# Route 0's early numbers from a corner, a split end, narrow diagonals and a later second key tile

## The chip, the cores and the metric

The kernel runs on the eight cores of one Trainium2 chip, two dies of four cores. Each core computes 64 of the 512 tokens, and nothing is exchanged. The metric is device time in microseconds of the slowest core.

## The reference

One block of a transformer: differential attention and latent attention side by side, gated and merged, then an expert layer (PEER). What matters here is the query and key projection at its head and the expert layer at its end:

```python
    h = rms_norm(x, attn_norm[l])
    proj = jnp.einsum('bsd,dc->bsc', h, w_in[l])          # ka, qa, ... are columns of it
    ...
    w = p[:, :, 0] - lam * p[:, :, 1]                     # differential attention
    ...
def peer(h, w_query, sub_keys, u_table, v_table):
    q = jnp.einsum('bsd,dp->bsp', h, w_query).reshape(b, s, PEER_HEADS, 2, PEER_HALF)
    scores = jnp.einsum('bshcp,hcnp->bshcn', q, sub_keys).astype(jnp.float32)
    s1, i1 = lax.top_k(scores[..., 0, :], PEER_TOPK)      # 16 of 128 keys
    s2, i2 = lax.top_k(scores[..., 1, :], PEER_TOPK)
    cand = (s1[..., :, None] + s2[..., None, :]).reshape(b, s, PEER_HEADS, PEER_TOPK * PEER_TOPK)
    cidx = (i1[..., :, None] * PEER_N_KEYS + i2[..., None, :]).reshape(...)
    top, pos = lax.top_k(cand, PEER_TOPK)                 # 16 of 256 sums
    eidx = jnp.take_along_axis(cidx, pos, axis=-1)
    gate = jax.nn.softmax(top, axis=-1).astype(h.dtype)
    ...
        u = jnp.take(u_table, ib, axis=0)
        a = jax.nn.gelu(jnp.einsum('btd,bthkd->bthk', hb, u), approximate=False)
        vsel = jnp.take(v_table, ib, axis=0)
        return jnp.einsum('bthk,bthkd->btd', gb * a, vsel)
```

The model width is 1024, 8 expert heads choose 16 experts each out of 16384.

## The kernel before

Raw Bass, with an order written out by hand for each engine and semaphores between them. Each engine's queue runs in the order of the program text, and a wait holds all that stands behind it.

**Start.** SyncE loads the first key tile in halves, x in five pieces (`X_PIECES`: chunks 0, 1, 2 to 3, 4 to 5, 6 to 7), and the second key tile behind piece 1. ScalarE rounds each chunk of x and each weight tile (`x_hi`, `w_hi`, helper `copy`, L849), VectorE makes the rest that rounding left (`x_lo` L1184, `w_lo` L1104). `first_key_products` (L478) then makes three products of 512 columns per chunk and tile, for two tiles of eight chunks, tile 1 three steps behind tile 0. POOL sums the squares of x (L410, L412) once all `x_lo` are made. Slot 0 of the ring holds x; qa1 is loaded into it behind that sum. TensorE goes on with a product of ones with the sum (`sum_mm`, L568), the query products qa0 and qa1 (`halves`, L443) and the key tiles 2 to 7 (L463).

**Differential weights.** `diagonal_of` multiplies a twin identity (two identities of 64 side by side) by the inverse sums, 128 x 128, and `turn_probs` (L550) uses it as the right side of four products per head; only the first 64 columns of each result are read.

**Expert layer.** TensorE makes query products for four head pairs (`query`, k = 0 to 3), turns them (L789) and scores them (L802). On 128 partitions lie 64 tokens of two heads, so there are 4 rounds of 16 experts, 64 units. `route(k)` on VectorE finds the 16 best of each key list in five steps (`top16`: max, index, replace, max, index), sums the 256 pairs, finds the 16 best of these, and writes expert numbers to `chosen` (`numbers_of`, a chain of seven instructions that ends at L1379). In round 0 the very best expert gets its number first (`best_numbered`, L1397), numbers 1 to 7 come behind the first max and index over the 256 sums, and 8 to 15 at the end. Routes 0 and 1 run ahead of the loop, routes 2 and 3 ahead of units 8 and 22 (`ROUTED_AT`), and `gates_of` of the rounds behind dots 0, 3, 11 and 25 (`GATED_AT`).

POOL gathers 128 rows of 8 KB for each unit (U and V of one expert per partition, L429) into eight places (`DEEP`), gather i once unit i - 8 is summed. For each unit VectorE makes the dot with U (L1436), ScalarE the gelu (L1088) and a scaled identity (L849), and TensorE adds the scaled V to bank 7 (L839, two products of 512 columns, four records). At the end VectorE adds x2 (L1441) and SyncE stores 256 KB (L394).

```python
                if i >= DEEP:
                    pool.wait_ge(summed, i - DEEP + 1)
                ...
                dve.wait_ge(rows_in[i % DEEP], 16 * (i // DEEP + 1))
```

## Time and profile before

| | |
|---|---|
| median of 3 runs | 435.15 us (434.63 to 435.64) |
| the profiled execution | 436.27 us |
| its span on the slowest core (7) | 434.2 us |
| spans of all cores | 428.0 to 434.2 us |
| granted TensorE clock, mean by core | 0.798 to 0.810 |
| TensorE busy | 332.1 us, 76% |
| VectorE busy | 208.8 us, 48% |
| ScalarE busy | 145.6 us, 34% |
| GpSimd busy | 81.8 us, 19% |
| moved by DMA | 125.06 MB, mean 288 GB/s |
| chain that ended last | PE 52%, DMA 29%, DVE 11%, issue 3%, ACT 3% |

The page also draws the span in 40 slices, a digit for the tenths in which an engine was busy. Times count from the span's first instruction. Engines are PE (TensorE), PEld (its weight loads), DVE (VectorE), ACT (ScalarE), POOL (GpSimd) and SP (SyncE); SPq is SyncE's issue of a DMA. A timeline row gives start, duration, engine, line, operation, out<-in with partitions x elements, the count, and in brackets how long the engine had been idle and what ended that. A float32 product shows as several records. A window's row gives the stretch, then its length and the busy time of PE, PEld, DVE, ACT and POOL with counts, then the granted clock (1.00 is 2.4 GHz, 0.50 is 1.2 GHz), the DMA share and GB/s.

### The profile page before, as it was taken

To read this page: it belongs to the slowest core of one execution; us is meant where nothing else is said; L and a number is where in the kernel's file an instruction comes from. 1 tells how busy PE (TensorE), PEld (TensorE's weight loads), DVE (VectorE), ACT (ScalarE), POOL (GpSimd) and SP (SyncE) were. 2 spreads that over 40 slices of the span, in tenths; PEclk is the share of its full clock that TensorE was granted. 3 is DMA by queue.
4 is the path that set the end of the run, shared out by engine and by line. 5 is a ranking of instruction groups with operands and counts; after the bars stand their busy time and mean duration, and the time that the engine had idled before them with its cause. 6 is when DMAs were issued, how large, how long until landed. Compare 5 with 4: busy or idle time off the path is not lost.

```text
span 434.2 us, 4377 instructions; the slowest of 8 cores (428.0 to 434.2 us)
## 1 busy us (share of the span) xinstructions
PE 332.1 (76%) x1550; PEld 162.4 (37%) x1550; DVE 208.8 (48%) x449; ACT 145.6 (34%) x331; POOL 81.8 (19%) x89
## 2 busy tenths in 40 slices
PE   1599999999999999999976652855266666666665
PEld 0477676777555477666643210200010101010100
DVE  2518433231687760012278699546953443434343
ACT  3533543443559652150211424311421212121211
POOL 0099000000000000000015060523052323232200
PEclk9999999999999999989997896755585555555556
DMA  7993899947392796999928999999999999999993
GB/s 164 275 345 136 276 286 279 386 160 285 117 338 127 254 328 242 341 337 297 326 106 254 309 337 344 345 341 341 346 338 309 343 343 348 341 346 340 335 330 126
DMA packets 15960, 125.06 MB, mean 288 GB/s; under 512 B 1823, under 2 KB 1951, under 8 KB 4292
## 3 DMA queue, kind: packets, MB, share of 16 engines
q0 software_dynamic: 9504, 68.16, 46.7%
q1 hardware_dynamic: 5996, 55.39, 37.7%
q10 hardware_dynamic: 440, 1.24, 1.0%
q8 instruction: 12, 0.20, 0.2%
q14 instruction: 8, 0.07, 0.1%
HBM read 124.52 MB, written 0.27 MB: 287 GB/s over the span
## 4 chain that ended last, share of the span: by engine, by line
PE 52%; DMA 29%; DVE 11%; issue 3%; ACT 3%; SPq 1%; POOL 0%; POOLq 0%; DVEq 0%; ACTq 0%
DMA ring<-in_experts,chosen 26%; PE wide_bank L443 15%; PE wide_bank L463 12%; PE wide_bank L839 4%; DVE region_c L1436 4%; PE wide_bank L688 3%; PE wide_bank L470 3%; PE wide_bank L478 3%; DMA ring<-in_xT 3%; PE wide_bank L514 2%; PE wide_bank L696 2%; PE wide_bank L536 1%; PE wide_bank L550 1%; PE wide_bank L534 1%; PE wide_bank L529 1%
## 5 line engine op out<-in xcount | busy, mean ns | idle before, releaser
L839 PE MATMUL wide_bank<-ring,region_c 128*64 128x512 f32 x256 | 111.3, 983 | 76.4 <-ACT region_c L849 75.8
L1436 DVE CUSTOM_DVE_ANT_0 region_c<-ring,wide_bank 128x1024 f32<-128x1024 f32 x64 | 78.1, 1221 | 82.5 <-DMA ring<-in_experts,chosen 80.8
L429 POOL DMA_INDIRECT ring<-in_experts,chosen x64 | 60.2, 940 | 304.6 <-DVE chosen L1397 177.6
L839 PEld LDWEIGHTS wide_bank<-ring,region_c 128*64 128x64 f32 x256 | 19.3, 194 | 167.2 <-ACT region_c L849 157.1
L1088 ACT ACTIVATE region_b<-region_b,small 128x1 f32<-128x1 f32 x64 | 18.8, 293 | 135.3 <-DVE region_b L1436 134.6
L463 PE MATMUL wide_bank<-x_part,w_part 128*128 128x512 f32 x216 | 51.9, 396 | 0.0
L463 PEld LDWEIGHTS wide_bank<-x_part,w_part 128*128 128x128 f32 x216 | 39.9, 188 | 10.8 <-issue 2.8
L1104 DVE TENSOR_TENSOR w_part<-ring,w_part 128x1024 fp32r<-128x1024 f32 x10 | 12.7, 1266 | 44.8 <-ACT w_part L849 44.8
L478 PE MATMUL wide_bank<-x_part,w_part 128*128 128x512 f32 x48 | 14.6, 465 | 14.4 <-ACT x_part L849 14.4
L443 PE MATMUL wide_bank<-ring,hoT 128*64 128x256 f32 x192 | 21.9, 381 | 0.0
L877 ACT ACTIVATE room_a<-wide_bank 128x512 f32<-128x512 f32 x18 | 10.7, 594 | 28.2 <-PE wide_bank L463 16.8
L478 PEld LDWEIGHTS wide_bank<-x_part,w_part 128*128 128x128 f32 x48 | 10.6, 229 | 17.9 <-issue 15.7
L849 ACT ACTIVATE w_part<-ring 128x1024 fp32r<-128x1024 f32 (+1 forms) x12 | 11.8, 987 | 15.2 <-DMA ring<-in_w 15.2
L443 PEld LDWEIGHTS wide_bank<-ring,hoT 128*64 128x64 f32 x192 | 13.5, 137 | 8.7 <-issue 2.3
L443 PE MATMUL wide_bank<-ring,region_b 128*64 128x256 f32 x128 | 15.6, 388 | 0.7 <-ACT region_b L849 0.6
L688 PE MATMUL wide_bank<-room_e,ring 128*128 128x256 f32 x64 | 14.5, 379 | 0.0
L470 PE MATMUL wide_bank<-ckv_part,uk_part 128*128 128x512 f32 x48 | 12.7, 407 | 0.0
L688 PEld LDWEIGHTS wide_bank<-room_e,ring 128*128 128x128 f32 x64 | 11.8, 190 | 1.4
L443 PE MATMUL wide_bank<-ring,logits 128*64 128x256 f32 x96 | 12.3, 419 | 0.0
L849 ACT ACTIVATE region_c<-room_a,region_b 128x64 f32<-128x64 f32 x32 | 11.1, 348 | 1.3 <-DVE room_a L1423 0.3
L849 ACT ACTIVATE region_c<-room_e,region_b 128x64 f32<-128x64 f32 x32 | 11.1, 348 | 1.0
L1317 DVE TENSOR_TENSOR logits<-wide_bank,rtotal 128x512 f32<-128x512 f32 x1 | 0.7, 692 | 22.1 <-PE wide_bank L713 22.1
(249 smaller groups left out, 400.8 us busy)
## 6 DMA issues: line engine op xcount, KB each, us to landing
ring<-in_w SPq DMA_DIRECT2D x14, 2048.0 KB, 13.7
ring<-in_w SPq DMA_DIRECT2D x2, 1536.0 KB, 11.9
ring<-in_w SPq DMA_DIRECT2D x2, 1152.0 KB, 9.7
ring<-in_xtok SPq DMA_DIRECT2D x1, 2048.0 KB, 10.1
region_a<-in_w SPq DMA_DIRECT2D x1, 2048.0 KB, 10.3
room_e<-in_w SPq DMA_DIRECT2D x1, 2048.0 KB, 15.8
room_b<-in_w SPq DMA_DIRECT2D x1, 2048.0 KB, 21.7
ring<-in_w SPq DMA_DIRECT2D x3, 512.0 KB, 11.1
```

Source lines behind the costliest of these rows:

```text
L429: nc.gpsimd.indirect_dma_start(pair_rows(i % DEEP), None, dram["experts"][:, :], bass.IndirectOffsetOnAxis(ap=chosen[:, i:i + 1], axis=0)) ...
L443: ins = mm(dest[g * OWN:(g + 1) * OWN, col:col + width], left(c, g), right[c][:, g * width:(g + 1) * width], start=(first and c == order[0 ...
L463: last = mm(dest, w_part[k % 2][a][:, c * P:(c + 1) * P], x_part[b][:, c, :], start=(c == 0 and n == 0), stop=(c == DC - 1 and n == 2))
L470: last = mm(dest, uk_part[a][:, c, col:col + P], ckv_part[b][c], start=(c == 0 and n == 0), stop=(c == RC - 1 and n == 2))
L478: return mm(bank[2 + k], w_part[k][a][:, c * P:(c + 1) * P], x_part[b][:, c, :], start=start, stop=stop)
L688: last = mm(dest[:, k * 256:(k + 1) * 256], x_tok[b][:, c * P:(c + 1) * P], weightT[:, b, :], start=(b == 0), stop=(b == TB - 1))
L839: last = mm(bank[7][g * OWN:(g + 1) * OWN, :], weighted_eye[:, i % DIAGS, :], expert_rows(1, i % DEEP)[:, g * HALF:(g + 1) * HALF], start= ...
L849: return nc.scalar.activation(dest, source, ACT.Copy, scale=scale)
L877: nc.scalar.activation(squares[:, n % 4, :], source, ACT.Square).then_inc(k_sq, 1)
L1088: nc.scalar.activation(gelu[:, i:i + 1], dots[:, i:i + 1], ACT.Gelu, scale=small[:, 6:7]).then_inc(gelued, 1)
L1104: v.tensor_tensor(w_part[k % 2][1][:], key_weights(k), w_part[k % 2][0][:].bitcast(F32), ALU.subtract).then_inc(w_lo, 1)
L1436: v.tensor_tensor_reduce(product, expert_rows(0, i % DEEP), h2_rows, 1.0, 0.0, ALU.mult, ALU.add, dots[:, i:i + 1]).then_inc(dotted, 1)
```

## The change

- In the start, pieces 2 and 3 of x are loaded ahead of the second key tile; that tile is rounded behind chunk 5, and its products run six steps behind (`LAG`). The sum product `sum_mm` moves behind qa0.
- The diagonal is 64 columns wide, and so are the products with it.
- In route 0, numbers 1 to 7 come from the 8 x 8 corner of the sums (`EARLY`), whose max and index take the place of those over 256; the full sums go on from the replace step. `numbers_of` takes the width of the square.
- Route 1 leaves the stretch ahead of the loop. Routes 1, 2 and 3 stand behind dots 3, 11 and 23, `gates_of` behind dots 0, 7, 15 and 27. ScalarE makes the exponentials of round 0 ahead of query copy 3, those of round 1 in the loop. The scores of round 2 wait for `shifted` instead of `numbered`.
- The last two units (`LAST`) are gathered in two transfers each, U rows and V rows of 4 KB, with row numbers of their own.
- The V products are 256 columns wide, into banks 7 and 4; the last addition and the store are made in two halves, the first once its half is summed.

```diff
-ROUTED_AT = {8: 2, 22: 3}
-GATED_AT = {0: 0, 3: 1, 11: 2, 25: 3}
+ROUTED_AT = {4: 1, 12: 2, 24: 3}
+GATED_AT = {0: 0, 7: 1, 15: 2, 27: 3}
...
             load_x(1)
+            load_x(2)
+            load_x(3)
             load_keys(D, 2 * D, ka_in[0])
-            for n in range(2, len(X_PIECES)):
-                load_x(n)
+            load_x(4)
...
-            sp.wait_ge(finished, 1)
-            sp.dma_start(out[:, :], merged).then_inc(stored, 16)
-            sp.wait_ge(stored, 16)
+            for half in range(2):
+                cols = slice(half * 256, (half + 1) * 256)
+                sp.wait_ge(finished, half + 1)
+                sp.dma_start(out[:, cols], merged[:, cols]).then_inc(stored, 16)
+            sp.wait_ge(stored, 32)
...
+                if i < UNITS - LAST:
+                    nc.gpsimd.indirect_dma_start(
...
+                else:
+
+                    n = i - (UNITS - LAST)
+                    pool.wait_ge(last_numbered, 2)
+                    for table, landed_rows in enumerate((rows_in[i % DEEP], last_v_in[n])):
+                        nc.gpsimd.indirect_dma_start(
+                            expert_rows(table, i % DEEP), None, dram["experts"].rearrange("n (t d) -> (n t) d", t=2),
+                            bass.IndirectOffsetOnAxis(ap=last_rows[:, table * LAST + n:table * LAST + n + 1], axis=0)
+                        ).then_inc(landed_rows, 16)
...
-                for step in range(DC + 3):
+                for step in range(DC + LAG):
...
-                    c = step - 3
+                    c = step - LAG
...
-                    last = (mm(dest, part, diag[:, a % 2, :], start=True, stop=True) if a < DA_TILES
+                    last = (mm(dest[:, 0:OWN], part, diag[:, a % 2, :], start=True, stop=True) if a < DA_TILES
...
-            pe.wait_ge(x_summed, 1)
-            mm(bank[0], ones[:], x_sum[:], start=True, stop=True).then_inc(sum_mm, 1)
             pe.wait_ge(own_normed, DC)
             pe.wait_ge(rowed, 2)
             pe.wait_ge(*landed("qa0"))
             halves(bank[6], own_half, slot("qa0", DC), every).then_inc(qa_mm, 1)
 
+            pe.wait_ge(x_summed, 1)
+            mm(bank[0], ones[:], x_sum[:], start=True, stop=True).then_inc(sum_mm, 1)
...
                 if k == 2:
-                    pe.wait_ge(numbered, 1)
+                    pe.wait_ge(shifted, 1)
...
+                if i >= UNITS - LAST:
+                    pe.wait_ge(last_v_in[i - (UNITS - LAST)], 16)
+                for half in range(2):
+                    for g in range(2):
+                        at = g * HALF + half * 256
+                        last = mm(bank[SUM_BANKS[half]][g * OWN:(g + 1) * OWN, 0:256], weighted_eye[:, i % DIAGS, :],
+                                  expert_rows(1, i % DEEP)[:, at:at + 256], start=(i == 0), stop=(i == UNITS - 1))
+                    if half == 0 and i == UNITS - 1:
+                        last.then_inc(half_summed, 1)
                 last.then_inc(summed, 1)
...
-                if c == 1:
+                if c == LAG - 1:
                     weights_hi(1)
...
-            pick_exps(0)
-            pick_exps(1)
+                if k == 2:
+                    pick_exps(0)
...
+                    chain(v.tensor_copy(top_f[:, 0:2, 0:EARLY], top_i[:, 0:2, 0:EARLY]))
...
+                    corner = [P, EARLY, EARLY]
+                    chain(v.tensor_tensor(cand_corner.rearrange("p (a b) -> p a b", a=EARLY),
+                                          top[:, 0, 0:EARLY].unsqueeze(2).to_broadcast(corner),
+                                          top[:, 1, 0:EARLY].unsqueeze(1).to_broadcast(corner), ALU.add))
+                    chain(v.max(best[:, 0, 0:EARLY], cand_corner))
+                    chain(v.max_index(pos[:, 0, 0:EARLY], best[:, 0, 0:EARLY], cand_corner))
+                    numbers_of(0, 0, EARLY, 3, EARLY)
                     top16(*found, range(2, 5))
...
+                top16([cand_row], [cand_row], [best[:, k, :]], [pos[:, k, :]], range(0 if k else 2, 5))
...
             route(0)
-            route(1)
...
-            dve.wait_ge(summed, UNITS)
-            v.tensor_tensor(merged, x2, bank[7], ALU.add).then_inc(finished, 1)
+            for half, (signal, count) in enumerate(((half_summed, 1), (summed, UNITS))):
+                cols = slice(half * 256, (half + 1) * 256)
+                dve.wait_ge(signal, count)
+                v.tensor_tensor(merged[:, cols], x2[:, cols], bank[SUM_BANKS[half]][:, 0:256], ALU.add).then_inc(finished, 1)
```

## Rows read from the trace of the kernel before

**Rows 1.** Windows, core 7: busy by engine, clock, DMA share, GB/s.
```profile
227.00:228.00 1.00, 1.00 (x12) 0.67 (x10) 0.93 (x3) 0.00 (x0) 0.85 (x1) 1.00 0.00 0
...
231.00:232.00 1.00, 0.00 (x0) 0.00 (x0) 0.93 (x6) 0.00 (x0) 0.73 (x2) 1.00 1.00 410
...
340.00:342.00 2.00, 1.09 (x4) 0.29 (x4) 0.56 (x3) 0.64 (x2) 0.94 (x1) 0.50 0.99 340
```

**Rows 2.** Timeline of POOL: gathers 0, 1, 8; then gather 4, issue to landing.
```profile
221.56 1.03 POOL L429 DMA_INDIRECT ring<-in_experts,chosen  x1 [177.60 <-DVE chosen L1397]
226.87 0.98 POOL L429 DMA_INDIRECT ring<-in_experts,chosen  x1 [4.28 <-DVE chosen L1379]
...
248.96 0.94 POOL L429 DMA_INDIRECT ring<-in_experts,chosen  x1 [13.79 <-PE wide_bank L839]
...
L429 POOL DMA_INDIRECT ring<-in_experts,chosen x1: 937/937/937, 230.6 to 230.6; - x1
...
DMA to landing us min/median/max: 14.1/14.1/14.1
```

**Rows 3.** Timeline of the first products; then L478 in two half-microsecond windows.
```profile
13.69 1.06 ACT L849 ACTIVATE w_part<-ring 128x1024 fp32r<-128x1024 f32 x1 [2.89 <-DMA ring<-in_w]
...
16.33 2.67 ACT L849 ACTIVATE x_part<-ring,consts 128x512 fp32r<-128x512 f32 x4 [1.59 <-DMA ring<-in_xT]
...
17.20 11.79 PE L478 MATMUL wide_bank<-x_part,w_part 128*128 128x512 f32 x43 [4.64 <-ACT x_part L849]
19.71 0.72 ACT L849 ACTIVATE x_part<-ring,consts 128x512 fp32r<-128x512 f32 x1 [0.70 <-DMA ring<-in_xT]
...
L478 PE MATMUL wide_bank<-x_part,w_part x3: 628/628/628, 19.5 to 20.3; 128*128 128x512 f32 x3
...
L478 PE MATMUL wide_bank<-x_part,w_part x4: 389/389/389, 22.3 to 22.9; 128*128 128x512 f32 x4
```

**Rows 4.** The load of qa1, issue to landing; the product that uses it.
```profile
L367 SPq DMA_DIRECT2D ring<-in_w x1: 327/327/327, 42.6 to 42.6; - x1
...
DMA to landing us min/median/max: 11.1/11.1/11.1
...
54.43 1.90 PE L443 MATMUL wide_bank<-ring,hoT 128*64 128x256 f32 x16
```

**Rows 5.** Timeline: a diagonal product of 128 columns and a one-column product.
```profile
147.34 2.05 PE L550 MATMUL wide_bank<-diag,logits 128*128 128x128 f32 x16
...
214.82 0.50 PE L821 MATMUL wide_bank<-small,consts 128*128 128x1 f32 x4
```

**Rows 6.** Timeline of DVE in route 0.
```profile
219.72 0.50 DVE L1353 MAX8 top<-wide_bank 128x8 f32<-128x128 f32 x2 [3.10 <-PE wide_bank L802]
...
225.06 0.43 DVE L1372 TENSOR_TENSOR region_c<-half_f,consts 128x256 f32<-128x256 f32 x1
...
226.43 0.17 DVE L1379 SCALAR_TENSOR_TENSOR chosen<-region_b 128x7 uint32<-128x7 f32 x1
```

**Rows 7.** Timeline of ACT and PE, query products 2 and 3.
```profile
232.77 0.47 ACT L849 ACTIVATE region_a<-wide_bank,small 128x256 f32<-128x256 f32 x1 [5.86 <-remote]
...
235.57 5.54 PE L443 MATMUL wide_bank<-room_b,region_b 128*64 128x256 f32 x32
...
243.91 1.28 ACT L1088 ACT_TABLE_LOAD   x1
...
246.21 5.35 PE L839 MATMUL wide_bank<-ring,region_c 128*64 128x512 f32 x16 [2.96 <-ACT region_c L849]
```

**Rows 8.** Timeline of the end on core 7.
```profile
427.26 1.22 DVE L1436 CUSTOM_DVE_ANT_0 region_c<-ring,wide_bank 128x1024 f32<-128x1024 f32 x1 [1.23 <-DMA ring<-in_experts,chosen]
...
429.25 1.72 PE L839 MATMUL wide_bank<-ring,region_c 128*64 128x512 f32 x4 [0.49 <-ACT region_c L849]
431.02 0.69 DVE L1441 TENSOR_TENSOR region_b<-region_b,wide_bank 128x512 f32<-128x512 f32 x1 [2.53 <-PE wide_bank L839]
431.74 0.35 SPq L394 DMA_DIRECT2D out<-region_b  x1
```

More of the change, by code:

```diff
@@ L81 @@
 PIECE_OF = (0, 1, 2, 2, 3, 3, 4, 4)
+LAG = 6
 PASSES = ((0, 0), (0, 1), (1, 0))
@@ L306, in program @@
     SCORE_BANKS = (6, 3, 6, 3)
+    SUM_BANKS = (7, 4)
     def square_no(k):
@@ L424, in _ @@
                     pool.wait_ge(best_numbered, 1)
-                elif i == 1 or i == TOPK // 2 or (i % TOPK == 0 and i):
+                elif i == 1 or i == EARLY or (i % TOPK == 0 and i):
                     pool.wait_ge(numbered, 1 if i == 1 else i // TOPK + 2)
@@ L837, in _ @@
                 pe.wait_ge(rows_in[i % DEEP], 16 * (i // DEEP + 1))
-                for g in range(2):
-                    last = mm(bank[7][g * OWN:(g + 1) * OWN, :], weighted_eye[:, i % DIAGS, :],
-                              expert_rows(1, i % DEEP)[:, g * HALF:(g + 1) * HALF], start=(i == 0),
-                              stop=(i == UNITS - 1))
+                if i >= UNITS - LAST:
[7 more added lines that the diff above has]
+                        last.then_inc(half_summed, 1)
                 last.then_inc(summed, 1)
@@ L1187, in _ @@
                     half_of_first(1, w_hi, w_lo)
-                if c == 1:
+                if c == LAG - 1:
                     weights_lo(1)
@@ L1364, in _, with numbers_of @@
             sums = [P, TOPK, TOPK]
[L1366 to L1370 removed]
+            def numbers_of(k, a, b, bits, side):
+                part, both = slice(a, b), [P, 2, b - a, side]
+                chain.add(v.tensor_scalar(half_i[:, 0, k, part], pos[:, k, part], bits, None, ALU.logical_shift_right))
+                chain(v.tensor_scalar(half_i[:, 1, k, part], pos[:, k, part], side - 1, None, ALU.bitwise_and))
                 chain(v.tensor_copy(half_f[:, :, k, part], half_i[:, :, k, part]))
[L1372 to L1376 removed]
+                found = hit[:, :, part, 0:side]
+                chain(v.tensor_tensor(found, half_f[:, :, k, part].unsqueeze(3).to_broadcast(both),
+                                      iota[:, 0:side].unsqueeze(1).unsqueeze(1).to_broadcast(both), ALU.is_equal))
+                chain(v.tensor_tensor(found, found,
+                                      top_f[:, 2 * k:2 * k + 2, 0:side].unsqueeze(2).to_broadcast(both), ALU.mult))
+                chain(v.tensor_reduce(pick[:, 0:2, k, part], found, AX_X, ALU.add))
                 skip = 1 if k == 0 and a == 0 else 0
@@ L1402, in route @@
                                       top[:, 2 * k + 1].unsqueeze(1).to_broadcast(sums), ALU.add))
-                found = ([cand_row], [cand_row], [best[:, k, :]], [pos[:, k, :]])
-                if k:
-                    top16(*found)
-                else:
-                    top16(*found, range(2))
-                    numbers_of(k, 0, TOPK // 2)
-                    top16(*found, range(2, 5))
+                top16([cand_row], [cand_row], [best[:, k, :]], [pos[:, k, :]], range(0 if k else 2, 5))
                 v.tensor_tensor(pick[:, 2, k], best[:, k], best[:, k, 0:1].to_broadcast([P, TOPK]), ALU.subtract
                                 ).then_inc(shifted, 1)
-                numbers_of(k, 0 if k else TOPK // 2, TOPK)
+                numbers_of(k, 0 if k else EARLY, TOPK, 4, TOPK)
+                if k == ROUNDS - 1:
+                    for table in range(2):
+                        cols = slice(table * LAST, (table + 1) * LAST)
+                        chain(v.tensor_scalar(last_f[:, cols], pick[:, 1, k, TOPK - LAST:], 2.0, float(table), ALU.mult,
+                                              ALU.add))
+                        v.scalar_tensor_tensor(last_rows[:, cols], pick[:, 0, k, TOPK - LAST:], 2.0 * KEYS,
+                                               last_f[:, cols], ALU.mult, ALU.add).then_inc(last_numbered, 1)
             def gates_of(k):
```

28 lines of the change are left out of this document (11 added, 17 removed).

## The prediction

> **What bounds the kernel now.** The granted clock is 0.80 to 0.81 on all cores, both dies' medians lie within 0.3 us, so nothing is disturbed. The page's row of slices comes next: TensorE is busy in nine or ten tenths up to about 212 us, DMA from about 228 us to the end, and one handover lies between. I then read windows of one and two microseconds around that handover [rows 1], the issues of the gathers [rows 2], the first products [rows 3] and the end [rows 8], all on core 7, the slowest.
> The handover: DMA moves nothing at 227, is full at 231 and stays full, 340 GB/s in a typical late window [rows 1]. A gather is 128 rows of 8 KB, 1.05 MB, so 3.07 us at that rate. Gather 1 is issued at 226.87 [rows 2], and the span ends 207.3 us later. On the other seven cores that distance is 205.9 to 208.4. So the time is that of the issue of gather 1 plus a fixed transfer of 63 gathers plus a tail. VectorE, ScalarE and TensorE cost something only before gather 1 and behind the last landing, unless they let the full queue run dry.
> The profiled execution took 436.27 us for a span of 434.2, 1.1 above the median of 435.15. I sum the change against it and take the difference off the median.
>
> **The change, part by part.**
> *Start.* TensorE stands still (from 12.6) until x chunk 2 arrives: the second key tile (512 KB) is loaded ahead of it and its copy starts at 13.69, chunk 2's at 16.33 [rows 3]. Then 43 products run in 11.79 us [rows 3]. With the order turned, chunks 2 and 3 take the place of the tile (13.7), 4 and 5 come near 16.3, the tile near 17.7; the last piece keeps its place behind the same bytes (19.71 [rows 3]). The 12 products of chunks 2 to 5 run from 14.5 to about 19.3. Behind the last piece lie 7 products of tile 0 and all 24 of tile 1. The pitch is 0.4 us early in the block and 0.2 later [rows 3]; over the whole block, 43 in 11.79 with nine at 0.2 more, that is 0.23 each when fast. 31 x 0.23 = 7.1 from 20.45 ends the block at 27.5, against 28.99 now: 1.5 us won. The granted clock reads 1.00 over the whole stage, so I go by the records: 628 ns behind the wait for chunk 2, 389 ns from about 21 on [rows 3]. If the gap of about 1.2 us before chunk 6 makes TensorE slow once more, nine products cost 0.2 more each and 0.3 is lost instead. By the Trainium skill, "TensorE: Matmul & The Clock Gate", section Loop structure matters more than you think, long DMA waits between matmuls make them run cold; the trace agrees for the wait before chunk 2, and by that rule the new gap speaks against this part (rival e).
> What is late next: the load of qa1 waits for POOL's sum of squares over x, which starts at the last x_lo, at 21.9 before and after. It is issued at 42.6 and lands 11.1 later, at 53.7; its product starts at 54.43 [rows 4]. Only 0.7 of the 1.5 us can pass. The second tile's subtraction on VectorE (1.23) now stands ahead of x_lo 6; it ends near 20.0, before chunk 6 is there, but if the tile lands 0.8 later it pushes the sum 0.4 back. Moving qa0 ahead of the sum product hides POOL's end (42.48) that TensorE would otherwise meet at 41.75; ScalarE waits for the lambda product behind both anyway. I take 0.5 off; bounds -0.3 and +0.7 on core 7 (slack of 1.3 on cores 0 and 4).
> *Narrow diagonals.* 16 records of 128 columns take 2.05 us; a product of one column takes as long per record, four in 0.50 [rows 5]. The loads of 128 weights set the pace, not the columns. I take 0; halved columns would give at most half of the 4 us that the four groups take, 1.9. VectorE's shorter copies are off the path.
> *Corner numbers.* In route 0, VectorE starts at 219.72 and writes numbers 1 to 7 at 226.43 [rows 6]. Now the 8 x 8 corner is summed and searched directly behind the first eight of each list. Left out ahead of these numbers: replace, second max and index of both lists, a cast, the sum over 256, max and index over 256. What stands there instead is small: from 221.20, an addition of 64 (0.22, between 0.17 for 7 [rows 6] and 0.43 for 256 [rows 6]), max 0.19 (0.25 for 128 [rows 6]), index 0.31, three integer steps 0.49 as now, and three steps over 128 elements at 0.29 instead of 0.43, with 0.03 between: the numbers start at 223.46. That is 2.97 earlier. Gather 0's issue ends at 222.6 [rows 2], so POOL is free. The removed max and index over 256 fall out of route 0 altogether, which ends no later (229.7 against 230.2).
> What is late next: gather 8. It needs the first expert summed, and this hangs on ScalarE and TensorE, not on gather 1: query copy at 232.77, the last query product from 235.57, table load at 243.91, sum from 246.21 [rows 7], gather 8 at 248.96 [rows 2]. The early exponentials take the exp ahead of the table load and the gates of head 0 off this chain; the table load stays: I get 248.5. Gather 4 landed 14.1 behind its issue, at 244.7 [rows 2], so gather 7 lands near 253.9 now, and 250.9 after. Bytes of a gather flow some 1.7 us behind its issue (gather 1: issued 226.87, nothing moves yet in the window that ends at 228 [rows 1, 2]): 250.2 for gather 8. The queue is then nearly dry, and a first ramp took from 228 to 231 to fill [rows 1]. I charge 0.6 and take 2.4. Bounds: 0.6 (queue dry for 2.4) and 3.0.
> Routes 1, 2 and 3 (8.9 us each) go behind dots 3, 11, 23. Behind each, seven gathers of 3.07 us are outstanding, 21.5 us, while the next sum is late by at most 8.9 plus 2.6 of table loads plus 4: cost 0. Only dot 4 is close, since gathers 8 to 11 alone cover it: gather 12 at about 257.2 against a queue that holds to 263. ScalarE's exponential of route 1 now costs two table loads in the loop; same cover. Query 2's scores wait for the end of route 0's search (227.7), TensorE is there at 233 or later.
> *Last gathers.* The last two are split in halves of 0.5 MB, U ahead of V. The dot starts when U is there, 1.54 us (half of 3.07) before V. Between landing and the sum lie 2.0 us (427.26 to 429.25 [rows 8]), and of these 1.54 now run beside V. Four issues of POOL instead of two (0.94 each) stand 20 us ahead of need. I take 1.5; bounds 1.0 and 1.6.
> A late window is full at 0.99 with eight gathers outstanding [rows 1], so I charge a halved gather nothing. The Trainium skill, "DMA: Bandwidth & Descriptors", section Bandwidth, wants 1 MiB in a transfer for three quarters of the peak; interpolating its table to about 280 GB/s, an estimate, the 2.1 MB would take 1.3 us longer and leave 0.2 of the 1.5. No row here shows a gather of half size.
> *Split end.* The sum's 4 records become 8 of half width; 32 records of 256 columns take 5.54 at the slow clock [rows 7], 0.17 each, so 8 take 1.4 to 1.8, no more than the 1.72 now [rows 8]. The addition behind it is 0.42 instead of 0.69 [rows 8], the other half and its store run beside the products, and the last store is 128 KB of the 256 that took 2.1: together 0.4, bounds 0 and 0.6.
> *Sum:* 0.5 + 0 + 2.4 + 1.5 + 0.4 = 4.8. 436.27 - 4.8 = 431.5 for a profiled execution like this one; 435.15 - 4.8 = 430.4 for the median.
>
> **The rivals.**
> (a) The queue runs dry at gather 8: corner numbers give 0.6 instead of 2.4, and 432.2. For it: ScalarE's copy at 232.77 waited 2.8 us behind the modelled end of query 2 for something the profile calls remote [rows 7]; on cores 4, 5 and 7 gather 8 is issued 21.8 to 22.1 behind gather 1, on the other five, without this pause, 18.4 to 18.5. With gathers 3 us earlier those may get it too. Against it: the queue takes 26 us to empty.
> (b) Slower: the same chain, hit again. The pause cost core 7 22.1 - 18.4 = 3.7 us, since TensorE also fell to half its clock in it: query 3's product took 5.54 [rows 7]. ScalarE and TensorE now pass this code with a fuller DMA queue. From 248.7 on, each microsecond that gather 8 is late is lost; the gain of 5.4 (4.8 with the 0.6 charged given back) is used up at 254.1. One more such pause gives 248.5 + 3.7 = 252.2 and 433.3, two give 255.9 and 437.0.
> (c) The halves lose what they hide: were each of the two added gathers to cost what I charge for a refill at gather 8, 0.6, the end would come 1.2 later, 431.6. Against it: in a full queue nothing is refilled.
> (d) Narrow diagonals do halve their products, and the start passes 0.7: 428.3.
> (e) TensorE is slow again behind the gap before chunk 6, the start loses 0.3 instead of winning 0.5: 431.2.
>
> **How the numbers follow.** Forecast 430.4: 0.50. (a) 0.18, (c) 0.08, (d) 0.07, (e) 0.10, (b) 0.05 (one pause or two), and 0.02 for 8 half-width records pacing each expert above 3.07 us, against which rows 7 speak. Lower end: all bounds at their best, 0.7 + 3.0 + 1.6 + 0.6 with a part of (d), 7.2: 428.0. Upper end: 0 + 0.6 + 1.0 + 0.2, 1.8: 433.3. A measurement here can tell about 0.2%, 0.87 us: faster means below 434.3. That holds in all but the worst of (a) and (b) and the 0.02, 0.90; within is 0.05; slower, from two pauses or the 0.02, is 0.05.
>
> **What would show it.** Start: last L478 record near 27.5, records of 389 ns behind chunk 6, qa1's product at its landing (53.7 to 54.1) and no longer after it. Diagonals: 16 records still about 2. Corner: numbers 1 to 7 about 3.7 us behind the first max instead of 6.7, DMA full from 228. Gather 8: 24 to 25 us behind gather 1, with a dip of the DMA share near 250. End: dot 63 starts before V's landing, the last addition 0.42. What would make it wrong: a distance from gather 1 to the end outside 205.4 to 207 (207.3 less 1.9, plus what gather 8 loses), that is, a transfer that isn't fixed; or a DMA share that falls behind 256.

## The result and the profile after

The changed kernel takes 433.08 us (median of 10 runs, 431.47 to 459.88) against 434.72 of the kernel before on the same chip (10 runs; the highest time of the changed kernel is a disturbed run, which the ratio and the nine runs below leave out). The ratio is 0.9951, 95% interval 0.9934 to 0.9968. That is 2.1 us less, between 1.4 and 2.9. The forecast was 4.8 less, at 430.4, more than twice what came. The time lies inside the range of 428.0 to 433.3, near its upper end. The profiled execution took 431.66 us, below the median of its runs, where that of before lay above its own, so the two spans may not simply be subtracted: distances within a trace and the timed ratios carry the argument.

Spans and clocks of all cores, kernel after:

```profile
core 0: 428.1 us, clock 0.817
core 1: 422.8 us, clock 0.810
core 2: 428.2 us, clock 0.809
...
core 5: 429.9 us, clock 0.813
...
core 7: 429.8 us, clock 0.805
```

The two dies are apart here. Over nine runs the slowest of cores 0 to 3 has 428.3 us on average, the slowest of cores 4 to 7 has 431.0, and the slowest core of all lies among 4 to 7 in each of the nine. With the 2 us that lie around a span, cores 0 to 3 alone would give 430.3.

*Corner numbers.* VectorE and POOL on core 5, timeline (start, length, engine, line, operation; after as [rows 2, 6] before):

```profile
217.09 0.50 DVE L1378 MAX8 top<-wide_bank 128x8 f32<-128x128 f32 x2 [3.11 <-PE wide_bank L822]
...
218.57 0.22 DVE L1428 TENSOR_TENSOR region_a<-top 128x64 f32<-128x64 f32 x1
...
220.97 0.17 DVE L1405 SCALAR_TENSOR_TENSOR chosen<-region_b 128x7 uint32<-128x7 f32 x1
```
```profile
218.93 1.03 POOL L440 DMA_INDIRECT ring<-in_experts,chosen  x1 [174.78 <-DVE chosen L1423]
221.41 0.98 POOL L440 DMA_INDIRECT ring<-in_experts,chosen  x1 [1.45 <-DVE chosen L1405]
...
246.83 0.93 POOL L440 DMA_INDIRECT ring<-in_experts,chosen  x1 [17.20 <-PE wide_bank L863]
```

Numbers 1 to 7 come 3.9 us behind the first max instead of 6.7, and gather 1 is issued 2.48 us behind gather 0 instead of 5.31: 2.83 us won, on all cores. The last row is gather 8, 25.4 us behind gather 1. On core 2 it is 18.0 behind:

```profile
220.85 0.98 POOL L440 DMA_INDIRECT ring<-in_experts,chosen  x1 [1.44 <-DVE chosen L1405]
...
238.83 0.94 POOL L440 DMA_INDIRECT ring<-in_experts,chosen  x1 [9.54 <-PE wide_bank L863]
```

The other cores go with their die: 18.0 to 18.9 on 0 to 3, 24.3 to 25.4 on 4 to 7. Windows around gather 8 on core 5 (columns: stretch, busy time of the engines, granted clock, DMA share, GB/s), against [rows 1]:

```profile
246.00:247.00 1.00, 1.00 (x8) 0.56 (x6) 0.93 (x4) 0.45 (x2) 0.17 (x1) 0.50 0.89 377
247.00:248.00 1.00, 1.00 (x8) 0.52 (x6) 0.93 (x5) 0.00 (x0) 0.76 (x1) 0.50 0.06 25
248.00:249.00 1.00, 1.00 (x8) 0.63 (x6) 0.93 (x3) 0.00 (x0) 0.96 (x1) 0.50 0.32 25
249.00:250.00 1.00, 1.00 (x12) 0.49 (x8) 0.97 (x3) 0.00 (x0) 0.43 (x2) 0.96 0.61 90
250.00:251.00 1.00, 0.20 (x2) 0.00 (x0) 1.00 (x2) 0.00 (x0) 0.73 (x2) 1.00 0.76 279
```

From 247 to 251 DMA moves 25 + 25 + 90 + 279 = 419 KB where four full windows at 340 move 1360: 941 / 340 = 2.8 us of transfer lost, as much as the corner won. Core 2 keeps a share of 0.92 or more from 246 to 250. The reason stands in the timeline of ScalarE and TensorE, core 5 (as [rows 7]), then ScalarE of core 2:

```profile
223.68 3.62 PE L463 MATMUL wide_bank<-room_e,region_b 128*64 128x256 f32 x32
...
234.41 5.81 PE L463 MATMUL wide_bank<-room_b,region_b 128*64 128x256 f32 x32
```
```profile
231.82 0.47 ACT L874 ACTIVATE region_a<-wide_bank,small 128x256 f32<-128x256 f32 x1 [7.54 <-remote]
...
242.82 1.28 ACT L1113 ACT_TABLE_LOAD   x1
```
```profile
226.79 0.47 ACT L874 ACTIVATE region_a<-wide_bank,small 128x256 f32<-128x256 f32 x1 [3.07 <-PE wide_bank L463]
...
234.94 1.28 ACT L1113 ACT_TABLE_LOAD   x1
```

```profile
232.00:233.00 1.00, 0.66 (x2) 0.29 (x2) 0.00 (x0) 0.29 (x1) 0.00 (x0) 0.50 1.04 320
```

The last row is a window of core 5. Query 2's product ends at 227.3 on core 5, ScalarE's copy of it starts 4.5 us later, released by something that the profile calls remote. The semaphore events say what it is: TensorE's own signal of that product comes at 231.79, where on core 0 it comes at 227.42, within 0.1 us of the modelled end of the product. Below, this is called the late signal, and the die that shows it the late die. TensorE does nothing while it waits (busy 0.00 in the windows from 228 to 232); then its granted clock is at the lower of its two levels (0.50 from 232.0), and query 3 takes 5.81 us instead of 3.62. All four cores of one die show this signal 4.1 to 4.5 us late; of the other four, none. Before, it was 2.8 us late on core 7, 1.9 on core 4, 1.4 on core 5 and 0.4 on core 6.

*Start.* The first block's products, core 5, and qa1's product (as [rows 3, 4]):

```profile
14.44 5.46 PE L498 MATMUL wide_bank<-x_part,w_part 128*128 128x512 f32 x12 [1.08 <-ACT x_part L874]
20.89 7.29 PE L498 MATMUL wide_bank<-x_part,w_part 128*128 128x512 f32 x31 [0.99 <-ACT x_part L874]
...
54.55 3.67 PE L463 MATMUL wide_bank<-ring,hoT 128*64 128x256 f32 x32
```

31 products behind the gap last 7.29 us, the block ends at 28.2 instead of 29.0 (core 7 before), and qa1 is met where it was met before, 54.55 against 54.43. But core 5 is not all cores. On cores 2 and 7 of the same execution the 31 products last 8.88 us; core 7:

```profile
19.67 8.88 PE L498 MATMUL wide_bank<-x_part,w_part 128*128 128x512 f32 x31 [2.51 <-ACT x_part L874]
```

Its qa1 product starts at 54.02, 0.4 earlier than before on the same core.

*Diagonals:*

```profile
L570 PE MATMUL wide_bank<-diag,logits 128*128 128x64 f32 x22 | 2.8, 277 | 0.0
```

277 ns for a record of 64 columns, and 281 for one of 128 before (32 in 4.3 us, against 4.1 now). *End,* core 5 (VectorE, and the weight loads that show where the last sum starts), against [rows 8]:

```profile
423.69 1.22 DVE L1471 CUSTOM_DVE_ANT_0 region_c<-ring,wide_bank 128x1024 f32<-128x1024 f32 x1 [1.21 <-DMA ring<-in_experts,last_rows]
...
425.68 0.29 PEld L863 LDWEIGHTS wide_bank<-ring,region_c 128*64 128x64 f32 x4 [0.95 <-ACT region_c L874]
...
426.80 0.85 DVE L1478 TENSOR_TENSOR region_b<-region_b,wide_bank 128x256 f32<-128x256 f32 x2 [1.89 <-PE wide_bank L863]
427.25 0.82 SPq L404 DMA_DIRECT2D out<-region_b  x2
```
```profile
423.00:424.00 1.00, 1.00 (x6) 0.46 (x6) 0.31 (x1) 0.19 (x1) 0.00 (x0) 0.50 0.66 270
424.00:425.00 1.00, 1.00 (x8) 0.47 (x4) 0.92 (x2) 0.05 (x1) 0.00 (x0) 0.50 0.04 16
```

Dot 63 starts while bytes of V still land; from it to the end of the span it is 6.2 us, against 6.9 before on core 7 (434.2 - 427.26). The mean of the eight cores is 6.2 against 7.0.

### The profile page after: what moved, and what is told of

Read it like the earlier page. It is cut to its first block, busy times and chain, and to the rows that moved or that the text cites. A ratio compares the mean times of both kernels' runs of the same rounds, so it can differ in the third digit from the quotient of the medians.

```text
span 429.9 us, 4902 instructions; the slowest of 8 cores (422.5 to 429.9 us)
## 1 busy us (share of the span) xinstructions
PE 327.9 (76%) x1806; PEld 189.0 (44%) x1806; DVE 209.8 (49%) x455; ACT 147.6 (34%) x333; POOL 83.5 (19%) x91
## 4 chain that ended last, share of the span: by engine, by line
PE 45%; DMA 31%; DVE 7%; POOL 6%; ACT 4%; issue 3%; another core or an unknown queue 2%; SPq 2%; POOLq 0%; ACTq 0%
DMA ring<-in_experts,chosen 21%; PE wide_bank L463 15%; PE wide_bank L483 8%; DMA ring<-in_experts,last_rows 4%; PE wide_bank L863 4%; PE wide_bank L708 3%; DMA ring<-in_xT 3%; PE wide_bank L490 3%; DMA ring<-in_w 3%; POOL x_sum L422 3%; DVE region_c L1471 2%; POOL x_sq L420 2%; PE wide_bank L716 2%; PE wide_bank L534 1%
## 5 line engine op out<-in xcount | busy, mean ns | idle before, releaser
L863 PE MATMUL wide_bank<-ring,region_c 128*64 128x256 f32 x512 | 108.4, 580 | 76.4 <-ACT region_c L874 74.4
L440 POOL DMA_INDIRECT ring<-in_experts,chosen x62 | 58.3, 940 | 298.0 <-DVE chosen L1423 174.8
L863 PEld LDWEIGHTS wide_bank<-ring,region_c 128*64 128x64 f32 x512 | 46.7, 199 | 137.9 <-ACT region_c L874 111.2
L483 PE MATMUL wide_bank<-x_part,w_part 128*128 128x512 f32 x216 | 51.9, 396 | 0.0
L498 PE MATMUL wide_bank<-x_part,w_part 128*128 128x512 f32 x48 | 15.6, 484 | 12.6 <-ACT x_part L874 12.6
L463 PEld LDWEIGHTS wide_bank<-ring,region_b 128*64 128x64 f32 x128 | 9.0, 137 | 5.6 <-issue 1.7
```

What stands on the lines that cost most here:

```text
L440: nc.gpsimd.indirect_dma_start(pair_rows(i % DEEP), None, dram["experts"][:, :], bass.IndirectOffsetOnAxis(ap=chosen[:, i:i + 1], axis=0)) ...
L463: ins = mm(dest[g * OWN:(g + 1) * OWN, col:col + width], left(c, g), right[c][:, g * width:(g + 1) * width], start=(first and c == order[0 ...
L483: last = mm(dest, w_part[k % 2][a][:, c * P:(c + 1) * P], x_part[b][:, c, :], start=(c == 0 and n == 0), stop=(c == DC - 1 and n == 2))
L498: return mm(bank[2 + k], w_part[k][a][:, c * P:(c + 1) * P], x_part[b][:, c, :], start=start, stop=stop)
L863: last = mm(bank[SUM_BANKS[half]][g * OWN:(g + 1) * OWN, 0:256], weighted_eye[:, i % DIAGS, :], expert_rows(1, i % DEEP)[:, at:at + 256], ...
```

## Experiments

**One part at a time.** Three kernels, each the kernel before with one part of the change, timed on one chip. Line numbers in rows are those of the kernel shown.

Corner numbers and the new places of the routes:

```diff
-ROUTED_AT = {8: 2, 22: 3}
+ROUTED_AT = {4: 1, 12: 2, 24: 3}
...
+                    chain(v.max(best[:, 0, 0:EARLY], cand_corner))
+                    chain(v.max_index(pos[:, 0, 0:EARLY], best[:, 0, 0:EARLY], cand_corner))
+                    numbers_of(0, 0, EARLY, 3, EARLY)
```

> The kernel before with the corner numbers and the new places of routes 1 to 3, nothing else. Theory (the corner's gain is lost on cores 4 to 7 because a signal of TensorE at the end of query 2 comes 4 to 4.5 us late there and gather 8 falls behind an empty DMA queue): gather 1 is 2.8 us earlier on every core; on cores 0 to 3 gather 8 is 18.0 to 18.9 us behind gather 1 and the distance from gather 1 to the end stays at 206 to 208; on cores 4 to 7 gather 8 is 24.3 to 25.4 behind, the DMA share falls under 0.5 for about 3 us and the distance grows by 2.5 to 3. Time: within 0.6 us of the kernel before. Rival (the corner passes in full and the missing gain is in the start or the tail): no such growth, and 2.4 to 2.8 us faster.

Measured: 0.9989 (0.998 to 0.9999), 0.5 us. On this chip it is cores 0 to 3 that have the late signal, so the dies have changed places. Gather 8 is 24.9 to 25.1 us behind gather 1 on them and 18.5 to 18.9 on cores 4 to 7. Core 1 and then core 5:

```profile
233.16 0.48 ACT L851 ACTIVATE region_a<-wide_bank,small 128x256 f32<-128x256 f32 x1 [7.55 <-remote]
```
```profile
228.81 0.47 ACT L851 ACTIVATE region_a<-wide_bank,small 128x256 f32<-128x256 f32 x1 [3.07 <-PE wide_bank L445]
```

Over 12 runs the slowest of cores 0 to 3 has 432.1 us, as in the runs of the kernel before (432.1); the slowest of cores 4 to 7 has 429.9 against 432.3. So this part is worth 2.4 us on the slowest core of the one die and nothing on that of the other, and the other sets the time. The theory's growth of the distance from gather 1 to the end by 2.5 to 3 us was too large: 208.2 to 209.5 here, on cores 4 to 7 206.3 to 208.6.

The new start:

```diff
+            load_x(2)
+            load_x(3)
             load_keys(D, 2 * D, ka_in[0])
...
-                for step in range(DC + 3):
+                for step in range(DC + LAG):
```

> The kernel before with the new order of the loads, products and copies at the start, and the sum product behind qa0, nothing else. Theory: the first block ends earlier but qa1's load caps it, and as in the profile of the changed kernel gather 1 comes 0.5 to 2 us earlier on the slowest cores (mean of the cores' gather 1 in the two profiles, less the corner's 2.83: 2.0): 0.5 to 2.0 us faster. Rival (the start gives nothing, chunk arrivals differ by more from core to core than the order is worth): within 0.3 us.

Measured: 1.0006 (0.999 to 1.0021). The rival holds, the start gives nothing. Core 2 of this kernel:

```profile
11.25 5.67 PE L480 MATMUL wide_bank<-x_part,w_part 128*128 128x512 f32 x15 [0.93 <-ACT x_part L852]
20.41 9.80 PE L480 MATMUL wide_bank<-x_part,w_part 128*128 128x512 f32 x31 [3.49 <-ACT x_part L852]
...
55.68 2.54 PE L445 MATMUL wide_bank<-ring,hoT 128*64 128x256 f32 x22
```

Behind a gap of 3.5 us the 31 products last 9.8 us instead of 7.3, and qa1's product starts at 55.7, where the latest of the eight cores had 54.6 before. The granted clock of core 2 says what changed: it falls to the lower level while TensorE stands idle from 17 to 20, and is back at 1.00 only at 26:

```profile
19.00:20.00 1.00, 0.00 (x0) 0.00 (x0) 0.00 (x0) 0.46 (x1) 0.00 (x0) 0.50 1.09 415
...
26.00:27.00 1.00, 1.00 (x6) 0.83 (x5) 0.00 (x0) 0.79 (x2) 0.92 (x2) 1.00 0.84 297
```

The records last 632 ns at the lower reading and 389 at 1.00, the two lengths of [rows 3], where the clock had read 1.00 all along. Cores 3, 4 and 6 take 8.8 to 8.9 us for the 31, the other four 7.3.

Halved last gathers and split end:

```diff
+                    for table, landed_rows in enumerate((rows_in[i % DEEP], last_v_in[n])):
...
+            for half, (signal, count) in enumerate(((half_summed, 1), (summed, UNITS))):
```

> The kernel before with the last two gathers in halves and the split end, nothing else. Theory: the stretch from the last dot's start to the end falls from 7.0 to about 6.2 us, U lands 0.4 us or more ahead of V; 1.3 to 1.9 us faster. Rival (the halved gathers lose what they hide, or the eight half-width records slow each unit down): under 0.5 us, with the last full stretch of the DMA queue later by the rest.

Measured: 0.9962 (0.9948 to 0.9977), 1.65 us. From dot 63 to the end it is 5.7 to 6.6 us on the eight cores. The three parts add up to 0.5 - 0.3 + 1.65 = 1.85 us, the whole change (with the diagonals, which are in none of the three) to 2.1. Within the intervals nothing is lost between the parts, the loss lies within them.

**Hold the gathers.**

```diff
+                if i == 1:
+                    pool.wait_ge(pq_out, 3)
```

> The changed kernel, but gather 1 and all behind it wait for ScalarE's copy of query 2, so next to no gather traffic runs while TensorE and ScalarE pass query 2. Theory (the late signal of TensorE on cores 4 to 7 comes with the gathers' traffic): ScalarE's copy of query 2 follows its product at once on all eight cores, as on cores 0 to 3 now. Gather 1 is 6 us later and the time 5 to 8 us longer. Rival (it belongs to that place of TensorE's code on those cores, whatever DMA does): the copy still comes 4 us late on cores 4 to 7.

Measured: 437.58 us, 1.0063 (1.0035 to 1.0092), 2.8 us more than before. ScalarE's copy of query 2 follows its product at once on all eight cores, here core 1, a core of the late die on this chip:

```profile
226.50 0.47 ACT L876 ACTIVATE region_a<-wide_bank,small 128x256 f32<-128x256 f32 x1 [3.07 <-PE wide_bank L465]
```

So it is the gathers that make the signal late. Gather 8 is then 11.0 to 12.0 us behind gather 1 on both dies. By the ratios the time is 4.9 us above the changed kernel (1.0063 - 0.9951 = 0.0112), though gather 1 comes 7.2 us later (9.67 us behind gather 0 instead of 2.48): 2.3 us of it came back behind gather 1; that it was at gather 8 fits the rows and is not shown by itself.

**Move TensorE's code.** In the trace of the changed kernel a packet of 16 KB of instructions starts within 1.1 us of the end of query 2 on all eight cores, which made a late fetch a suspect. (In the kernel before it starts 1.3 to 3.2 us ahead of that end, on cores with a late signal and without.)

```diff
+            for _ in range(100):
+                pe.wait_ge(filled, 1)
             first_key_products()
```

> The changed kernel with 100 empty waits at the head of TensorE's code, which moves every later place of that code 100 instructions on. Theory A (TensorE's signal at the end of query 2 is late because TensorE there comes to a piece of code that is still being fetched behind the gathers' traffic; one die is far from it): the instruction packet of 16 KB that lies within 1 us of the end of query 2 in all traces moves to about 220 to 222 us, ahead of the traffic, the signal of query 2 is at once on all eight cores, and gather 8 is 18 to 19 us behind gather 1 unless the next piece of code is met before it; up to 1.8 us faster than the changed kernel. Rival B (the late signal comes with traffic at that time, wherever the code lies): it stays 4 us late on one die and the time is that of the changed kernel.

Measured: 0.9939 (0.9915 to 0.9963), the time of the changed kernel. The packet has moved out of 222 to 236 us; it is now found between 216 and 220 (queue row, core 5). ScalarE's row has not changed:

```profile
q8 instruction: 1, 0.02, 1.9%
```
```profile
229.36 0.47 ACT L877 ACTIVATE region_a<-wide_bank,small 128x256 f32<-128x256 f32 x1 [7.54 <-remote]
```

The signal is 4.1 to 4.6 us late on cores 4 to 7 as before. Theory A, the fetch of TensorE's code, falls.

**Three gathers ahead.** As held, but from gather 3 on, so that DMA is full over the end of query 2.

```diff
+                if i == 3:
+                    pool.wait_ge(pq_out, 3)
```

> The changed kernel, but gather 3 and all behind it wait for ScalarE's copy of query 2; gathers 0 to 2 go out as before and keep DMA busy over the end of query 2. If TensorE's late signal comes with the gathers' bytes in flight, it is 4 us late on one die as before; if it comes with POOL issuing gathers at that time or with more of them in the queue than three, it is at once on all eight cores.

Measured: 430.35 us, a single execution. ScalarE on core 0, and DMA there:

```profile
226.51 0.47 ACT L876 ACTIVATE region_a<-wide_bank,small 128x256 f32<-128x256 f32 x1 [3.07 <-PE wide_bank L465]
...
234.49 0.47 ACT L876 ACTIVATE region_a<-wide_bank,small 128x256 f32<-128x256 f32 x1 [5.36 <-remote]
```
```profile
224.00:226.00 2.00, 2.00 (x22) 1.35 (x20) 1.83 (x8) 0.00 (x0) 0.00 (x0) 1.00 0.97 328
226.00:228.00 2.00, 0.95 (x10) 0.26 (x6) 1.38 (x4) 0.86 (x2) 0.75 (x1) 1.00 1.00 397
```

With DMA at 0.97 and 1.00 query 2's signal is at once on all eight cores. It is query 3's, after POOL has issued gathers 3 to 7, that is late now, by 2.3 to 3.0 us, on cores 0 to 3 only. So bytes in flight are not enough; the lateness goes with POOL's issues or with more than three gathers in the queue. The expert loop of the changed kernel speaks against the queue's length alone. There gather i + 8 is issued as soon as expert i is summed, so about seven gathers are outstanding at each sum; of the 248 sum signals that the traces of cores 4 to 7 hold, half come within 0.02 us of the product's modelled end and two more than 0.5 us behind it (2.15 and 1.35). What is left is the series of POOL's issues into a queue that is just filling. That it is the cause, and why on one die, stays open.

One rival was not tested, the recording of the profile itself. In every trace the late die also lacks records: in the changed kernel cores 4 to 7 hold 949 to 963 of the 1024 landing events of the gathers, cores 0 to 3 hold 1022 to 1024, and the dies hold equally many landing events of all other transfers. With the gathers held, where query 2's signal is on time, this die still lacks 32 to 68 of them. No run tells whether writing these events takes part in the lateness.

> The same kernel as in the look with three gathers ahead of query 2's copy, timed. The look showed query 2's signal at once on all eight cores, query 3's 2.3 to 3.0 us late on one die, and gather 8 at 21.3 to 22.3 us behind gather 1 there in place of 24.3 to 25.4. Theory (the changed kernel loses its corner gain to the dry queue at gather 8 alone, and the late signal goes with the number of gathers issued, not with bytes in flight): 430.1 to 430.8 us, 0.989 to 0.992 of the kernel before, no dip of the DMA share behind 245. Rival (the single time of the look was a low one): that of the changed kernel, 0.994 to 0.996.

Measured: 431.25 us, 0.9918 (0.9902 to 0.9935): 1.4 us better than the changed kernel by the ratios (0.9951 - 0.9918 = 0.0033). The median lies above the 430.8 that I gave, the ratio within its bounds. The DMA share behind 245 has no dip (0.95 or more in the windows of cores 1 and 2 up to 254).

**Take query 3 out of the way of gather 8.**

```diff
+            query_round(1)
+            query_round(2)
...
                 last.then_inc(summed, 1)
+                if i == LATE_QUERY:
+                    query_round(3)
...
+                if i == LATE_QUERY:
+                    query_out(3)
+                    score_outs(3)
```

> The changed kernel with query 3, its scores and ScalarE's three copies moved behind the sum of expert 7, since routing 3 is only wanted at dot 24. Theory (gather 8 is late on one die because the first sums wait behind queries 2 and 3): on the late die gather 8 comes 7 us earlier than 25 us behind gather 1, even with the late signal, so at 18 to 19 us, DMA has no dip there, and the distance from gather 1 to the end is 205 to 206.5 on all cores; 1.5 to 1.8 us faster than the changed kernel, 0.9915 to 0.992 of the kernel before. Rival (the dip costs nothing at the end, the missing time is elsewhere): the dip goes and the time stays at 0.995.

Measured: 430.38 us, 0.9895 (0.9871 to 0.992), the best of all, 2.4 us under the changed kernel by the ratios. The changed kernel with its code moved, timed on the same chip, has 0.9939, and against that it is 1.9. Core 7, where the signal is as late as ever:

```profile
220.72 0.98 POOL L441 DMA_INDIRECT ring<-in_experts,chosen  x1 [1.44 <-DVE chosen L1415]
239.73 0.93 POOL L441 DMA_INDIRECT ring<-in_experts,chosen  x1 [10.79 <-PE wide_bank L868]
```
```profile
231.20 0.47 ACT L881 ACTIVATE region_a<-wide_bank,small 128x256 f32<-128x256 f32 x1 [7.61 <-remote]
```
```profile
246.00:248.00 2.00, 0.00 (x0) 0.00 (x0) 1.86 (x7) 0.00 (x0) 0.00 (x0) 0.69 1.01 344
248.00:250.00 2.00, 0.00 (x0) 0.00 (x0) 1.93 (x4) 0.00 (x0) 0.00 (x0) 0.50 0.96 319
```

Gather 8 is 19.0 us behind gather 1 and DMA has no dip (0.93 or more from 226 to 266), so the late signal no longer empties the queue. Two things came out otherwise than expected: the gain is larger than 1.5 to 1.8, and the distance from gather 1 to the end is 205.4 to 207.6 on the eight cores, not 205 to 206.5. Something of the lateness may remain, as the slowest of cores 4 to 7 has 428.5 us on average and that of cores 0 to 3 427.3 (432.5 and 431.9 in the kernel before).

The same kernel with the corner undone (numbers 1 to 7 from the 256 sums again):

```diff
-                    numbers_of(0, 0, EARLY, 3, EARLY)
...
+                    top16(*found, range(2))
+                    numbers_of(k, 0, EARLY, 4, TOPK)
```

> The kernel with the late query 3, with the corner numbers undone (numbers 1 to 7 come again from the 256 sums). Theory (the corner is worth its full 2.8 us once nothing lets the queue run dry at gather 8): gather 1 is 2.83 us later behind gather 0 (5.31 instead of 2.48), the distance from gather 1 to the end stays at 205.4 to 207.6, and the time is 2.4 to 2.8 us above the kernel with the late query 3 (430.4): 432.8 to 433.2, about 0.9955 of the kernel before. Rival (most of the 2.7 us between the changed kernel and the late query comes from something else than the corner's masked gain): under 1.5 us above it.

Measured: 432.21 us, 0.9951 (0.9939 to 0.9964), 1.8 us above the late query by the medians and 2.4 by the ratios. The late query was timed on another chip; a kernel on this one that differs from it by eight products at the start alone (below) has 430.10 and 0.990, which makes 2.1 and 2.2. With both intervals the difference is 1.2 to 3.6 us, or 1.4 to 3.0 on the one chip. So the rival (under 1.5) is unlikely and not shut out, and the corner is worth about 2 us of its 2.8 once gather 8 is in time. Gather 1 is 5.31 us behind gather 0 as expected, but the distance from gather 1 to the end, expected at 205.4 to 207.6, is 203.2 to 205.6: a part of the late start is made up behind gather 1, which the prediction's fixed distance does not have.

**The start again.** Empty products in the gap ahead of the seventh chunk, on the kernel before with the new start:

```diff
+                    if step == LAG:
+                        for _ in range(10):
+                            mm(bank[7], w_part[0][0][:, 0:P], x_part[0][:, 0, :], start=True, stop=True)
```

> The kernel before with the new start alone, plus ten empty products in the gap ahead of the seventh x chunk. Theory (the start gives nothing because on the slow cores the 31 products behind the gap last 8.8 to 9.8 us in place of 7.3, the rest being capped by qa1): the 31 products last 7.3 us on all cores, qa1's product starts at 54.1 or earlier on the slowest instead of 54.7 to 55.7; 0.3 to 0.9 us faster than the start alone. Rival (the length of the block is not what sets gather 1): the products speed up and the time stays that of the kernel before within 0.1%.

Measured: 0.9996 (0.9979 to 1.0013). Core 1:

```profile
18.10 2.44 PE L485 MATMUL wide_bank<-x_part,w_part 128*128 128x512 f32 x10
20.38 7.23 PE L480 MATMUL wide_bank<-x_part,w_part 128*128 128x512 f32 x31
...
53.71 3.62 PE L445 MATMUL wide_bank<-ring,hoT 128*64 128x256 f32 x32
```

The 31 products last 7.2 us on all eight cores, and the granted clock of core 1 stays at 1.00 through the stage, so the 8.8 to 9.8 of the start alone is the lower clock behind idle time. qa1's product starts at 54.0 or earlier. The time is that of the kernel before within 0.1%, as the rival says (the length of the block is not what sets gather 1), though the interval is wider than that. Against the start alone the ratio falls by 0.001, 0.4 us, which these intervals can't tell from nothing. Two more kernels asked the same of the start with the late query, the old start and eight empty products:

> The kernel with the late query 3, with the old order of loads, products and copies at the start. Theory (the new start is worth nothing on the slowest core, as measured alone at 1.0006): within 0.3 us of the kernel with the late query 3, 0.989 to 0.990 of the kernel before. Rival (it is worth 0.5 us as forecast and was hidden by scatter): 0.5 us or more above it, 0.9907 or more.

> The kernel with the late query 3, with eight empty products in the gap ahead of the seventh x chunk. Alone on the kernel before the ten empty products took the 31 products behind the gap from 8.8 or 9.8 us to 7.2 on every core and the time to 0.9996. Theory: 31 products in 7.2 to 7.3 us on all cores and 0 to 0.5 us faster than the late query 3 alone. Rival (the length of the block does not set gather 1): no difference.

Measured: the old start 430.30 us, 0.9918 (0.9899 to 0.9937); the empty products 430.10 us, 0.990 (0.9885 to 0.9914). By the medians all three are within 0.3 us; by the ratio the old start is the slowest of them, by up to 1 us, so a small gain of the start is not excluded. Eight empty products were too few: on cores 0 and 2 they end at 18.2 and 18.5, 2 us before the chunk, and core 0 takes 8.9 us for its 31.

## Why the prediction was wrong

The direction was right; the size was not. Of the 2.7 us that are missing, the corner term lost 1.9 (2.4 forecast, 0.5 measured alone) and the start 0.8 (0.5 forecast, -0.3 measured alone); the interval of the corner lies clear of its forecast, that of the start ends just under it.

*Corner, the term that failed.* The step that failed is the charge for gather 8 behind a nearly dry queue: "I charge 0.6 and take 2.4". The gain itself (2.97) was 2.83. But gather 8 was forecast 24.6 us behind gather 1 (248.5 - 223.9), with its bytes 1.7 us later, just ahead of the end of gather 7 at 27.0 behind (250.9). It was issued 25.4 behind; the queue was dry 25.6 behind (247 - 221.4), and windows were full again only from 251, 4.2 us after the issue. That is 2.8 us of transfer in place of 0.6: gather 8 came 0.8 us later than forecast, the queue was empty 1.4 us earlier, and the refill took 4.2 us from the issue. The ramp from 228 to 231, which the prediction had read in [rows 1], stood in the sum with 0.6. One cause of the late issue is that the pause which I had priced as it was before, 2.8 us on core 7, grew to 4.5 with earlier gathers; query 3 again ran at the lower clock behind it (5.81 us, 5.54 before). This is rival (a), which had 0.18 and gave the corner 0.6; measured alone it is 0.5. Rival (b), a second pause, had 433.3, near the 433.08, but that is luck: there is one late signal per core at this place, a longer one, and not two. The 433.1 is rather (a) and (e) together, 430.4 + 1.9 + 0.8. What should have told me more: three of eight cores showed the pause before, all on one die, and [rows 7] rested on it. I gave it a chance of 0.18, but it was in the trace already, on three of the four cores of one die, and the time is that of the slowest core.

*Start.* 0.5 forecast, with -0.3 and 0.7 as bounds; alone it measured -0.3 (-0.9 to 0.4 us won). The step that failed is that the products behind the new gap run at 0.23 us each. On the slow cores of the start-only kernel they ran at 0.28 to 0.32 us each, so rival (e) is shown as to the products; that the time did not fall when they were made fast again says that the block's end is worth nothing either way, or less than these runs can tell. It fits the cap by qa1's load, which the prediction had seen. By the Trainium skill, "TensorE: Matmul & The Clock Gate", section Loop structure matters more than you think, waits for DMA between matmuls make them run cold; 9.80 us for 31 records behind a gap of 3.49 and 7.23 behind busy empty products agree.

*Last gathers and split end.* 1.5 + 0.4 = 1.9 forecast, 1.65 measured (1.0 to 2.3). From dot 63 to the end 0.8 us went (7.0 to 6.2 in the mean of the cores); the rest is put down to dot 63 no longer waiting for V. Rival (c), in which the halves lose 1.2, is out. By the Trainium skill, "DMA: Bandwidth & Descriptors", section Bandwidth, I had estimated 1.3 us lost on transfers of 512 KB, which would leave 0.6 of the 1.9; the 1.65 measured speaks against it for halves that stand in a full queue.

*Diagonals.* 0 forecast; 277 ns per record instead of 281. Rival (d) is out.

*Routes 1 to 3* moved at no cost that shows (they were never timed apart from the corner). The test of the prediction's own words: gather 8 "24 to 25 us behind gather 1, with a dip of the DMA share near 250" was seen at 24.3 to 25.4, with the dip at 247 to 251, on one die; "a distance from gather 1 to the end outside 205.4 to 207" was named as the sign of a wrong step, and it is 207.2 to 209.0 on cores 4 to 7 and 204.9 to 207.4 on the others.

## What to carry to other kernels

When a transfer queue is the bound, an earlier first transfer pays only if the next one that waits on compute moves with it: size the dry time at that point from the queue's end and the refill, not from a row of a kernel in which the gathers started later, and do it for the worst core, since one die with a late signal sets the time of all eight. Work that nobody needs yet (query 3, whose scores are first used behind dot 23) does not belong in front of the first buffer that must come free; moving it was worth 1.9 to 2.4 us, about as much as the change itself. A reordering that opens a gap ahead of TensorE's products has to be charged with the slower products behind the gap: up to 2.5 us for 31 of them here.

## What was not expected of the hardware

- TensorE's semaphore signal at the end of a product came 4.1 to 4.6 us behind the product's modelled end on the four cores of one die, in each kernel that has the corner numbers and issues gathers 1 to 7 at once; 0.4 to 2.9 us behind where the gathers start 2.8 us later. No signal was late on the other die, nor on any core while at most three gathers had been issued. Which die it is changed from chip to chip (cores 4 to 7 in two sets of runs, 0 to 3 in the others). It did not go with the fetch of TensorE's code, nor with the number of outstanding gathers alone. The traces of the same die lack 2 to 9% of the landing events of its gathers in every run. The mechanism is open.
- Neighbouring cores get the x chunks at different times: the products behind the seventh chunk start at 16.2 us on cores 1, 3 and 4 and at 19.6 to 20.9 on 0, 2, 5 and 7. The span differs by about 5 us for it within a die (422.5 and 428.2), which no change of order at the start removed.
- After a dry moment the queue needed more than 4 us from the issue of gather 8 to a full window on core 5 (246.83 to 251), against the 1.7 us to the first bytes that I had taken from gather 1.
- How long the idle time ahead of TensorE's products is does not by itself say whether they will be slow: on core 6 of the changed kernel 31 products behind a gap of 2.40 us took 7.31 us at a granted clock of 1.00, on core 7 behind 2.51 us they took 8.88 with the clock at 0.50 from 20 to 23.
